# First phase of the feed-forwards with input tiles stationary and weights streamed 512 columns at a time

**Profile.** How to read it: one execution, slowest core, us unless ns; L and a number is a source line. 1 busy time by engine, 2 the same in 40 slices (tenths; PEclk the granted TensorE clock), 3 DMA queues, 4 the chain that set the end, 5 groups by cost and what they waited for, 6 DMA issues and landing times.

```text
span 1779.8 us, 28020 instructions
## 1 busy us (share of the span) xinstructions
PE 1736.0 (98%) x11282; PEld 1561.6 (88%) x11282; DVE 1368.7 (77%) x1830; ACT 936.2 (53%) x1173; POOL 293.2 (16%) x219
## 2 busy tenths in 40 slices
PE   6999999999999999999999999999999999999998
PEld 5888898988888888889888898898888998998887
DVE  5997644798789978687987779878755699778654
ACT  6554464755355544566554445756544546555433
POOL 1000100220210001050000149510000099010000
PEclk9999999999999999999999999999999999999999
DMA  7767443467667666524666544343555344335551
GB/s 275 276 254 267 173 148 119 155 253 267 240 256 288 260 225 248 213 96 190 237 260 256 215 166 143 142 166 142 189 189 189 122 161 153 135 139 192 189 189 48
DMA packets 53232, 348.28 MB, mean 196 GB/s; under 512 B 6769, under 2 KB 10114, under 8 KB 13058
## 3 DMA queue, kind: packets, MB, share of 16 engines
q1 hardware_dynamic: 53122, 346.73, 52.7%
HBM read 345.65 MB, written 1.05 MB: 195 GB/s over the span
## 4 chain that ended last, share of the span: by engine, by line
PE 87%; DVE 8%; ACT 3%; POOL 1%; issue 0%; DMA 0%; SPq 0%; ACTq 0%; DVEq 0%; POOLq 0%
PE bank L926 39%; PE bank L925 21%; PE bank L881 7%; PE bank L883 7%; PE bank L882 7%; DVE wl L1964 3%; DVE bank L2441 2%; ACT wh L1497 1%; PE bank L896 1%; DVE arena L2488 1%; DVE arena L2460 1%; PE bank L1430 1%; PE bank L906 0%; DVE arena L2459 0%; DMA raw<-in_chunks 0%
## 5 line engine op out<-in xcount | busy, mean ns | idle before, releaser
L1964 DVE TENSOR_TENSOR wl<-raw,wh 128x2048 fp32r<-128x2048 f32 (+1 forms) x279 | 644.3, 2311 | 250.2 <-ACT wh L1497 249.5
L926 PE MATMUL bank<-xx,wh 128*128 128x512 f32 x1920 | 671.0, 394 | 0.0
L1497 ACT ACTIVATE wh<-raw 128x2048 fp32r<-128x2048 f32 (+1 forms) x279 | 526.2, 1886 | 200.4 <-PE bank L926 174.1
L925 PE MATMUL bank<-xx,wl 128*128 128x256 f32 x1920 | 539.9, 281 | 15.1 <-DVE wl L1964 15.1
L926 PEld LDWEIGHTS bank<-xx,wh 128*128 128x128 f32 x1920 | 360.4, 188 | 81.8
L926 PE MATMUL bank<-hx,wh 128*128 128x512 f32 x1216 | 422.0, 390 | 0.0
L925 PEld LDWEIGHTS bank<-xx,wl 128*128 128x128 f32 x1920 | 363.8, 189 | 15.2 <-issue 15.1
L925 PE MATMUL bank<-hx,wl 128*128 128x256 f32 x1216 | 343.4, 282 | 1.2 <-DVE wl L1964 1.2
L881 PE MATMUL bank<-xx,wh 128*128 128x256 f32 x1008 | 292.4, 290 | 2.5 <-ACT arena L1631 1.4
L882 PE MATMUL bank<-xx,wh 128*128 128x256 f32 x1008 | 286.2, 284 | 0.0
L883 PE MATMUL bank<-xx,wl 128*128 128x256 f32 x1008 | 286.0, 284 | 0.0
(11 more groups left out here) (332 smaller groups left out, 1889.1 us busy)
## 6 DMA issues: line engine op xcount, KB each, us to landing
raw<-in_chunks SPq DMA_DIRECT2D x263, 1024.0 KB, 4.8
arena<-in_ada SPq DMA_DIRECT2D x48, 1024.0 KB, 4.9
raw<-in_chunks SPq DMA_DIRECT2D x16, 768.0 KB, 4.2
arena<-in_bias_rows SPq DMA_DIRECT2D x1, 2048.0 KB, 17.1
x<-in_x SPq DMA_DIRECT2D x4, 256.0 KB, 5.3
arena<-in_w_uk SPq DMA_DIRECT2D x1, 1024.0 KB, 4.8
arena<-in_w_uv SPq DMA_DIRECT2D x1, 1024.0 KB, 9.9
out<-x SPq DMA_DIRECT2D x8, 128.0 KB, 2.1
```

Of the source, the lines that this page charges most:

```text
L925: pe.matmul(o[:, 0:T], lo_w, halves[:, 0, :], start=start, stop=False, skip_group_check=True)
L926: return pe.matmul(o.rearrange("p (h t) -> p h t", h=2), hi_w, halves, start=False, stop=stop, skip_group_check=True)
L1497: act.activation(wh[:, c % RING, at], raw[:, c % RING, at], ACT.Copy).then_inc(hi_made.sem, 1)
L1964: dve.tensor_tensor(wl[:, c % RING, at], raw[:, c % RING, at], wh[:, c % RING, at].bitcast(F32), ALU.subtract).then_inc(lo_made.sem, 1)
```

**Old kernel.**

| what | before |
|---|---|
| median of 3 runs (lowest, highest) | 1783.65 us (1779.46, 1787.22) |
| span of the profiled execution | 1779.8 us |
| TensorE matmul busy | 1736.0 us, 98% of the span, 11282 instructions |
| VectorE busy | 1368.7 us, 77% |
| ScalarE busy | 936.2 us, 53% |
| DMA, mean over the span | 196 GB/s |
| chain that ended last | PE 87%, DVE 8%, ACT 3%, POOL 1% |
| lines of the chain | L926 39%, L925 21%; L881, L882, L883 7% each |
| first-phase matmuls | L926 with 512 columns x1920, L925 with 256 columns x1920 |

**Computes.**

```python
def rmsnorm(x, g):
    return x * lax.rsqrt(jnp.mean(x * x, axis=-1, keepdims=True) + EPS) * g

def swiglu(h, w_in, w_out):
    a, b = jnp.split(h @ w_in, 2, axis=-1)
    return (jax.nn.silu(a) * b) @ w_out

# four times, stages ffn0 to ffn3
x = x + 0.5 * swiglu(rmsnorm(x, g), ffn_w_in, ffn_w_out)
# twice, stages sq0 and sq1
h = jnp.square(jax.nn.relu(u @ w_up)) @ w_down
```

**Patch.** The roles of the operands in the first phase are turned round. A step is now two chunks for both kinds, each holding 4 of the 8 input tiles by 512 columns (256 gate and 256 up columns, or 512 columns of the squared kind, which then has 8 steps). A tile of 128 tokens of `xh` or `xl` is stationary, and 512 columns of `wh` or `wl` stream past it, three matmuls for each input tile and token block. All three products are accumulated in one bank, with tokens on the partitions. 1/rms is then one number per partition (`rtok`), given to ScalarE as the scale of the Silu and to VectorE as the scalar of one operation. The hidden activations `fh` or `qh` are brought back to features on the partitions by transposes on TensorE, 4 in a step of the gated kind and 8 in one of the squared kind, placed between the two chunks of the next step, and `hx` is written from PSUM. The sums for the rms have `xn` stationary and a column of ones moving. The loops over steps are written out on all engines.

```diff
-            def up(c, st, turn, first):
-                pe.wait_ge(lo_made.sem, shifted(c + 1, turn, per))
-                tiles = [(k, f) for k in range(KT) for f in range(2)] if c == c0 else [(k, f) for f in range(2) for k in range(KT)]
-                for k, f in tiles:
...
-                    last = pair(bank[first + f], k, *tile_of(c, k, f, T), xx[:, k, :, :], start=(k == 0), stop=(k == KT - 1))
+            def up(st, half):
+                c = c0 + 2 * st + half
+                pe.wait_ge(lo_made.sem, c + 1)
+                if st >= 3 and half == 0:
+                    pe.wait_ge(hl_made.sem, hl_made.at(s, st - 2))
+                for kk in range(4):
+                    k, at = 4 * half + kk, slice(kk * 512, (kk + 1) * 512)
...
+                    for b in range(TB):
+                        o, tok = bank[up_bank(s, st) + b], slice(b * P, (b + 1) * P)
+                        pe.matmul(o, xh[:, k, tok], wh[:, c % RING, at], start=(k == 0), stop=False, skip_group_check=True)
+                        pe.matmul(o, xh[:, k, tok], wl[:, c % RING, at], start=False, stop=False, skip_group_check=True)
+                        last = pe.matmul(o, xl[:, k, tok], wh[:, c % RING, at], start=False, stop=(k == KT - 1), skip_group_check=True)
                 last.then_inc(chunk_used.sem, 1)
+            def turn_h(st):
+                pe.wait_ge(h_made.sem, h_made.at(s, st + 1))
+                src, o = (fh if KIND[s] == "ffn" else qh), turned(s, st)
+                for f in range(step_tiles(s)):
+                    for b in range(TB):
+                        last = pe.transpose(o[:, f, b * P:(b + 1) * P], src[:, b, f * P:(f + 1) * P], ident[:, :])
+                last.then_inc(h_turned.sem, 1)
+            for st in range(steps):
+                up(st, 0)
+                if st > 0:
+                    turn_h(st - 1)
+                up(st, 1)
...
# ScalarE, one step of the gated kind
-                act.activation(ra, psum[:, 4:6, T:2 * T], ACT.Copy).then_inc(right_out.sem, 1)
-                act.activation(fs, ra, ACT.Silu).then_inc(act_made.sem, 1)
-                act.activation(rb, psum[:, 6:8, T:2 * T], ACT.Copy).then_inc(right_out.sem, 1)
-                act.activation(hx[:, mine, 0, :], fh, ACT.Copy).then_inc(hh_made.sem, 1)
+                act.activation(hx[:, n * st:n * (st + 1), 0, :], turned(s, st), ACT.Copy).then_inc(hh_made.sem, 1)
+                    for b in range(TB):
+                        last = act.activation(fs[:, b, :], bank[first + b][:, 0:T], ACT.Silu, scale=rtok[:, 1, b:b + 1])
# VectorE, one step of the gated kind
-                dve.tensor_tensor(ra, psum[:, 4:6, 0:T], ra, ALU.add).then_inc(a_made.sem, 1)
-                dve.tensor_tensor(ra, ra, both, ALU.mult).then_inc(gate_scaled.sem, 1)
-                dve.tensor_tensor(fs, fs, both, ALU.mult).then_inc(silu_scaled.sem, 1)
-                dve.tensor_tensor(rb, psum[:, 6:8, 0:T], rb, ALU.add).then_inc(b_made.sem, 1)
-                dve.tensor_tensor(fh, fs, rb, ALU.mult).then_inc(h_made.sem, 1)
-                dve.tensor_tensor(hx[:, mine, 1, :], fh, hx[:, mine, 0, :].bitcast(F32), ALU.subtract).then_inc(hl_made.sem, 1)
+                dve.tensor_tensor(hx[:, mine, 1, :], turned(s, st), hx[:, mine, 0, :].bitcast(F32), ALU.subtract).then_inc(hl_made.sem, 1)
+                    for b in range(TB):
+                        last = dve.scalar_tensor_tensor(out=fh[:, b, :], in0=bank[first + b][:, T:2 * T], scalar=rtok[:, 1, b:b + 1], in1=fs[:, b, :],
+                                                        op0=ALU.mult, op1=ALU.mult)
```

More of the change, by code:

```diff
@@ L22 @@
 FF2 = 4096
-FF2_STEPS = FF2 // 256
+FF2_STEPS = FF2 // 512
 EPS = 1e-6
@@ L125, in feed_forward @@
     def feed_forward(kind, w_in, w_out):
-        ff = w_out.shape[0]
-        starts = [i * 256 + half for i in range(ff // 256) for half in ((0, FF) if kind == "ffn" else (0,))]
-        out = columns(w_in, starts)
+        ff, out = w_out.shape[0], []
+        w = tiles(w_in)
+        for i in range(ff // 256 if kind == "ffn" else ff // 512):
+            if kind == "ffn":
+                step = np.concatenate([w[:, :, i * 256:(i + 1) * 256], w[:, :, FF + i * 256:FF + (i + 1) * 256]], 2)
+            else:
+                step = w[:, :, i * 512:(i + 1) * 512]
+            out += [step[:, 0:4], step[:, 4:8]]
         for g in range(4):
@@ L168, in at @@
         return self.first[stage] + (self.times[stage] if n is None else n)
-def shifted(value, turn, per_turn):
-    return value if turn is None else turn * per_turn + value
 def build(nc, A, out, upto=None):
@@ L194, in build @@
     KIND = {s: k for k, s in STAGES}
-    CHUNKS_OF = {"ffn": 2 * FF_STEPS + 4 * len(DOWN["ffn"]), "sq": FF2_STEPS + 4 * len(DOWN["sq"]), "even": 16, "odd": 11, "mix": 26}
+    CHUNKS_OF = {"ffn": 2 * FF_STEPS + 4 * len(DOWN["ffn"]), "sq": 2 * FF2_STEPS + 4 * len(DOWN["sq"]), "even": 16, "odd": 11, "mix": 26}
     base, n_chunks = {}, 0
@@ L212, in build @@
     rstd = sb("rstd", [P, T])
+    rtok = sb("rtok", [P, 2, TB])
     ident = sb("ident", [P, P])
@@ L248, in build @@
     c = Carver(FF_TILES * 2 * T)
-    ra, rb, fs, fh = (c.take(512, TWO[0], f=2) for _ in range(4))
+    fs, fh = c.take(512, TWO[0], f=2), c.take(512, TWO[0], f=2)
     ada_raw = c.take(2 * CHUNK, "p (b n) -> p b n", b=2)
@@ L256, in build @@
     c = Carver(FF2_TILES * 2 * T)
-    qa, qh = c.take(512, TWO[0], f=2), c.take(512, TWO[0], f=2)
+    qh = c.take(1024, TWO[0], f=2)
     qy = c.take(4 * T, "p (b t) -> p b t", b=4)
@@ L350, in build @@
     stat_made = signal("stat_made")
-    gate_scaled = signal("gate_scaled")
-    silu_scaled = signal("silu_scaled")
     root_made = signal("root_made")
@@ L368, in build @@
     xl_made = signal("xl_made")
-    right_out = signal("right_out")
-    a_made = signal("a_made")
-    b_made = signal("b_made")
     left_added = signal("left_added")
@@ L375, in build @@
     h_made = signal("h_made")
+    h_turned = signal("h_turned")
     hh_made = signal("hh_made")
@@ L482, in build @@
             steps = FF_STEPS if kind == "ffn" else FF2_STEPS
[L483 to L487, removed]
+            for g in (act_made, h_made, h_turned, hh_made, hl_made):
                 g.plan(s, steps)
@@ L575, in build, with up_steps, step_tiles, up_bank @@
     NEXT = {s: n for (_, s), (_, n) in zip(STAGES, STAGES[1:])}
[L577 to L594, removed]
+    def up_steps(s):
+        return FF_STEPS if KIND[s] == "ffn" else FF2_STEPS
+    def step_tiles(s):
+        return 2 if KIND[s] == "ffn" else 4
+    def up_bank(s, i):
+        return 2 + 2 * ((i + (KIND[s] == "ffn")) % 3)
+    def turned(s, i):
+        b = up_bank(s, i)
+        return psum[:, b:b + step_tiles(s) // 2, :].rearrange("p b (f t) -> p (b f) t", f=2)
     def down_chunks(s):
-        n_in, steps = ffn_chunks(s)
-        c = base[s] + n_in * steps
+        c = base[s] + 2 * up_steps(s)
         for g in range(4):
@@ L622, in build @@
         ada_made.plan(s, 1)
+    ADA_LOAD = {2: 1, 4: 2, 5: 3, 7: 4, 8: 5, 9: 6}
+    ADA_STEP = {1: 0, 2: 1, 3: 2, 5: 3, 6: 4, 8: 5, 9: 6}
     ADA_AFTER = {1: 7, 3: 8, 4: 9, 6: 10, 9: 11}
@@ L649, in sp_small, with load @@
             sp.dma_start(bfox[32:40, :], A["fox_b_f"].rearrange("a h -> h a")).then_inc(wsm_loaded.sem, 16)
-        def load(c, source=None, turn=None, per_turn=0):
+        def load(c):
             if c >= RING:
[L654 to L658, removed]
+                sp.wait_ge(lo_made.sem, c - RING + 1)
+            sp.dma_start(raw[:, c % RING, wide(c)], A["chunks"][c, :, wide(c)]).then_inc(loaded[c % RING].sem, 16)
         def sp_ffn(s):
-            n_in, steps = ffn_chunks(s)
             c0 = base[s]
@@ L673, in load_ada, with step @@
                     sp.wait_ge(ada_summed.sem, times)
[L674 to L679, removed]
+                sp.dma_start(ada_raw[:, slot, :], A["ada"][n + (24 * l + first), :, :]).then_inc(ada_loaded[slot].sem, 16)
+            def step(st):
+                c = c0 + 2 * st
+                for half in range(2):
+                    load(c + half)
                 if s == "ffn0" and st == 0:
@@ L690, in step @@
                     load_ada(0, 0, None)
[L691 to L698, removed]
+                if st in ADA_LOAD:
+                    n = ADA_LOAD[st]
+                    load_ada(n, n % 2, ada_summed.at(s, n - 1))
+            for st in range(up_steps(s)):
+                step(st)
             for g, j, c, k, n in down_chunks(s):
@@ L896, in keep_clock, with pe_token_sums @@
                 pe.matmul(bank[b][:, 0:P], ident[:, :], ident[:, :], start=True, stop=True)
+        def pe_token_sums(s):
+            at, first = bank[0][:, 0:TB], 0 if s == "rms0" else 6
+            if first:
+                pe.wait_ge(six_folded.sem, six_folded.at(s))
+                for b in range(TB):
+                    pe.matmul(at[:, b:b + 1], six[:, 0, b * P:(b + 1) * P], ones[:, 0:1], start=(b == 0), stop=False, skip_group_check=True)
```

(182 more changed lines are left out.)

**Predicted.** TensorE, busy for 98% of the span, was taken as the bound: 13 to 15 us saved on matmuls, 42 us added by transposes, rms sums under 1 us, net 28 us more, less a few: 1808 us, 1786 to 1823 in 8 of 10.

**Effect.** The kernel now needs 1.7% more time.

| what | before | after |
|---|---|---|
| median (lowest, highest) | 1781.62 us (1779.46, 1787.22), 4 runs | 1813.2 us (1809.32, 1814.55), 4 runs |
| ratio to before, 95% interval | | 1.017 (1.0149 to 1.0191) |
| span of the profiled execution | 1779.8 us | 1810.6 us |
| TensorE matmul busy | 1736.0 us | 1768.8 us |
| VectorE, ScalarE busy | 1368.7, 936.2 us | 1233.6, 889.0 us |

What follows compares the result with a forecast made beforehand.

Steps and rivals of the forecast that it cites:

- what VectorE and ScalarE are spared is worth nothing: Every step: TensorE, busy for 98% of the span, bounds the kernel, so work spared on VectorE and ScalarE lies beside the path.
- the streamed columns stay the same, so only the fixed part of a matmul can be saved: Two chunks: 24,576 columns before and after; only a matmul's fixed part, about 0.014 us, may change; 512 columns take 0.226 us.
- A saving of 13 to 15 us: First phases: a step of two chunks takes 10.85 us instead of 11.10 us, over 60 steps (44 gated, 16 squared).
- the transposes: On TensorE, where it had no gap: 304 added transposes at 0.139 us each, from a group of three, 42 us.
- that nothing outside the first phase changes: Second phase: the prediction gave no term for it; it summed TensorE time for the changed matmuls, transposes and rms sums.
- that the new rms sums are worth less than 1 us: Sums for the rms: the new form changes the time by less than 1 us either way.
- the 28 us of the forecast's sum: Whole kernel: net 28 us more; a few taken off as the transposes' distance came from a group of three only.

**Why the prediction was right, and where two of its steps missed.**

**The outcome and its cause.** The kernel went from 1781.6 to 1813.2 us; 1808 us was forecast, within 1786 to 1823. The main cause is the 304 transposes that TensorE does to turn the hidden activations. With the transposes alone left out of the changed kernel, so that its second phases multiply unturned numbers, it took 1777.6 us, 35.6 us less, and was level with the kernel before (ratio 0.9984). The engine that does them is the one with no free time: it was busy for 98% of the span before and after, and its only new wait in the feed-forwards is 0.7 us.

**Right: what VectorE and ScalarE are spared is worth nothing.** Their busy times fell by 135 and 47 us, and the kernel still lost 31 us. In the feed-forwards TensorE had waited for their split of the weights 16.3 us, 15.1 us of it at the very start, and it waits 14.5 us there now.

**Right: the streamed columns stay the same, so only the fixed part of a matmul can be saved.** The forecast had 0.226 us for a matmul of 512 columns, from the pace of pairs (0.347 us for 768 columns) and of single matmuls (0.120 us for 256). The trace shows 0.227 us. 48 of them are 10.88 us, against 11.10 us for 32 pairs in a gated step and 11.31 us in a squared one, where the pairs had run at 0.353 us. A saving of 13 to 15 us was forecast; over the first phases, with the transposes left out, it is 13 us, and about 16 us without what the first rms sums cost (below). Of these, about 3 us come from the 0.353 us of the squared kind, which the forecast did not have.

**Right in kind, too large in size: the transposes.** The forecast took 0.139 us each from a group of three, 42 us in all. Inside a full queue the starts of two transposes lie 0.109 us apart, and the last of a turn, with the return to the stream, costs about 0.14 us; together 0.116 us a transpose, about 35 us. The Trainium skill, in "TensorE: Matmul & The Clock Gate", Part 4, has about 390 ns for a 128x128 bf16 transpose in isolation and about 275 ns for one inside a kernel; a 32-bit one here lasts 272 ns, close to the second, but a series is priced by the distance of its starts, 0.109 us.

**Missed: that nothing outside the first phase changes.** The prediction had no term for the second phase, and its 1216 pairs of matmuls slowed down from 0.347 to 0.354 us, 8 us in all. The new 16-byte tile is declared ahead of the large buffer that holds `hx` and moves it by 32 bytes, from byte 147616 to byte 147648 of each partition. With that tile declared behind the buffer, and not one instruction changed, the pair took 0.347 us again and the kernel 1805.7 us; with the transposes left out it kept the slow pace. In the kernel before, the same shift made 0.349 us of 0.347 us in the second phase and, in the first phase of the squared kind, whose operands did not move, 0.347 us of 0.353 us (one run). So the declaration of the tile is shown to be the cause in the changed kernel; through which buffer it acts, and what decides how much it costs, is open.

**Missed: that the new rms sums are worth less than 1 us.** In the very first feed-forward the sums are 16 products with a single moving column, one after the other, 4.0 us in all; before, they were 8 products with 256 moving columns, 3.3 us, and the clock stayed at full. During the new ones the granted clock fell from full (2.4 GHz) to half (1.2 GHz), and the matmuls behind them started 0.427 us apart instead of 0.227 us until about 36 us. Spread two at a time between the matmuls, the same sums left the clock at full, and that first phase took 2.6 us less, in one run. The first phase of the first feed-forward lost 6.5 us where those of the other three gated ones lost 3.0 us each, so the step is worth about 3.5 us in the changed kernel's trace; in two other traces with the sums together the fall ended 1 to 2 us earlier.

**The sum.** Transposes +35, matmuls of 512 columns -16, second phase +8, first sums +3.5, which makes 31 us, the measured loss. Taking a few microseconds off the 28 us of the forecast's sum was a step in the wrong direction: the transposes were indeed cheaper, by 7 us, but the two missing terms, 11 to 12 us, were larger. That 1808 us came so near is in part luck, as these errors offset each other.

**What to carry to other kernels.**

When one engine is busy for 98% of the span, ask of a change only what it does to that engine: relief for the others was worth nothing here, and helper work moved onto it (here transposes) counted in full. Price a matmul by the distance of starts in a stream, not by its own duration; two stream lengths in the trace give the fixed part and the part per column. Compare the pace of untouched loops before and after: a shift in memory can pass for an effect of the change. Here it helped to declare the new small tile behind the large buffer; that this helps elsewhere is not shown, as the same shift also made one loop of the kernel before faster.

**What the runs showed of the hardware.**

- A shift of the buffers, of `hx` by 32 bytes, changes the pace of a stream of matmuls whose instructions are untouched: with `hx` at byte 147616 a pair took 0.347 us, at byte 147648 0.354 us in the changed kernel and 0.349 us in the kernel before. A stream whose own operands did not move went from 0.353 to 0.347 us a pair (one trace of each kernel). Whether VectorE and ScalarE were busy made no difference (0.234 and 0.233 us for the 512-column part).
- The clock can fall although TensorE never stands idle: it went from full to half during 4.0 us of 32-bit products with one moving column. The 60 turns of four or eight transposes, up to 0.9 us each, stood in a stream at full clock and did not.
- A 32-bit transpose of 128 columns starts 0.109 us after the one before it, nearly as long as a product with 256 columns of the split format takes (0.120 us from start to start). A stream of 512-column matmuls, each with its own stationary tile, goes at 0.227 us. The Trainium skill, in "TensorE: Matmul & The Clock Gate", Back-to-back issue gap, has N/2.4 + 2.5 ns for an isolated matmul, which is 216 ns for 512 columns, and about 131 ns in a sustained stream; for these operands the measured 227 ns decides, near the first and far from the second.
